# The output product from operands split in a high part and a remainder, with the raw weights resting in taken chunks during the merge

### Which function is being tuned?

```python
    gates = jax.nn.sigmoid(gate_c.reshape(B, T, N_BRANCH, D_MODEL))
    merged = gates[:, :, 0] * att_out + gates[:, :, 1] * rwkv_out
    h = h + merged @ w_out[l]          # (1024, 1024) @ (1024, 1024), float32
    h = h + hierarchical_moe(rmsnorm(h, norm_ffn_g[l]), w_grp[l], b_grp[l], w_exp[l], b_exp[l],
                             e_gate[l], e_up[l], e_down[l])
```

### What was edited?

`w_out` is loaded raw early in the merge, into columns 0 to 1023 of the eight chunks of `cT` whose contents have been split by then. ScalarE rounds it from there into `wout`, two chunks in each of the merge's steps 3 to 6. In route ScalarE writes the high part `msh` of a block, VectorE its remainder `msl` and, once, the remainder `woutl` of the weights. TensorE runs 24 matmuls for each half of a block's product in place of 8. The remainder of block n+2 is made at the start of VectorE's router of block n. The normalised rows move into a chunk of `cT`, and merge goes on with the semaphores of the projection.

```diff
@@ merge
+    ld, wh_done, wl_done, mm = t["w_in_loaded"][0], t["w_high"], t["w_low"], t["chunk_done"]
+    SPENT_LD, SPENT = 16 * (ALL // 2), ALL
...
             for j in range(1, KD):
-                sp.wait_ge(wl_done, j)
+                sp.wait_ge(wl_done, SPENT + j)
                 load_weights_out(j)
                 if j > 1:
                     sp.wait_ge(dn, 2 * (j - 1))
                     load_gates(j)
-            sp.dma_start(t["wout"][:, :, :], d["w_out"].rearrange("l (c p) n -> p (l c) n", p=P)).then_inc(t["wout_loaded"], 16)
+                if j == 1:
+                    wo = d["w_out"].rearrange("l (c p) n -> p (l c) n", p=P)
+                    sp.wait_ge(al_done, 4 * K2)
+                    for k, ch in ((0, CH_Q), (K2, CH_RR)):
+                        sp.dma_start(cT[:, ch:ch + K2, 0:D], wo[:, k:k + K2]).then_inc(t["wout_loaded"], 16)
...
             for j in range(1, KD):
                 high(j)
+                if j == 3:
+                    act.wait_ge(t["wout_loaded"], 32)
+                if j >= 3:
+                    for k in range(2 * (j - 3), min(2 * (j - 2), KD)):
+                        act.activation(t["wout"][:, k], cT[:, source[k], 0:D], ACT.Copy).then_inc(t["wout_high"], 1)
+            act.wait_ge(t["wout_high"], KD)
@@ route
-        ms = sb("ms", [P, 2, KD, P])
+        woutl = sb("wout_low", [P, KD, D], F32R)
+        msh, msl = sb("msh", [P, 2, KD, P], F32R), sb("msl", [P, 2, KD, P], F32R)
...
-        xn = sb("xn2", [P, 2, D])
+        xn = cT[:, CH_K:CH_K + 2, 0:D]
...
             v.wait_ge(ld, 7 * 16)
+            def low(n, u):
+                v.wait_ge(msr, n + 1)
+                v.tensor_tensor(msl[:, u], cT[:, CH_MIX:CH_MIX + KD, bass.ds(P + n * P, P)], msh[:, u].bitcast(F32), ALU.subtract).then_inc(mlo, 1)
...
-            def router(n, link):
+            def router(n, u, link, ahead=True):
+                if ahead:
+                    low(n + 2, u)
                 v.wait_ge(lgd, n + 2)
...
+            low(0, 0)
+            for k in range(KD):
+                v.tensor_tensor(woutl[:, k], cT[:, wout_raw[k], 0:D], wout[:, k].bitcast(F32), ALU.subtract).then_inc(wlo, 1)
+            low(1, 1)
             link = Chain(v, own, 3)
+            v.wait_ge(wlo, KD)
             norm(0, 0, 0, link)
             norm(1, 1, 0, link)
-            router(0, link)
+            router(0, 0, link)
...
                     norm(n + 1, k, i + 1, link)
                     ranks(n - 1, link)
-                    router(n, link)
+                    router(n, (k + 1) % 2, link)
...
-            pe.wait_ge(t["wout_loaded"], 16)
...
+                    c = slice(hf * 512, hf * 512 + 512)
                     for k in range(KD):
-                        last = pe.matmul(ps_h[u][:, hf * 512:hf * 512 + 512], ms[:, u, k], wout[:, k, hf * 512:hf * 512 + 512],
-                                         start=(k == 0), stop=(k == KD - 1))
+                        pe.matmul(ps_h[u][:, c], msh[:, u, k], wout[:, k, c], start=(k == 0), stop=False)
+                    pe.wait_ge(mlo, n + 1)
+                    for k in range(KD):
+                        pe.matmul(ps_h[u][:, c], msl[:, u, k], wout[:, k, c], start=False, stop=False)
+                    for k in range(KD):
+                        if first:
+                            pe.wait_ge(wlo, k + 1)
+                        last = pe.matmul(ps_h[u][:, c], msh[:, u, k], woutl[:, k, c], start=False, stop=(k == KD - 1))
                 last.then_inc(mm, 1)
```

More of the change, by code:

```diff
@@ L281, in project @@
     loaded, stored = t["w_in_loaded"], (gs0, gs1)
+    t["chunk_done"], t["w_high"], t["w_low"] = mm, wh_done, wl_done
     STEPS = ALL // 2
@@ L1113, in merge @@
 def merge(nc, sems, t, d):
-    ld, gl0, gl1, wsp, wh_done, wl_done, ah_done, al_done, mm, gm, dn = sems(*(f"g_{k}" for k in "ld gl0 gl1 wsp wh wl ah al mm gm dn".split()))
+    gl0, gl1, ah_done, al_done, gm, dn = sems(*(f"g_{k}" for k in "gl0 gl1 ah al gm dn".split()))
+    ld, wh_done, wl_done, mm = t["w_in_loaded"][0], t["w_high"], t["w_low"], t["chunk_done"]
+    SPENT_LD, SPENT = 16 * (ALL // 2), ALL
     HALF = SEQ // 2
@@ L1156, in _ @@
             for j in range(KD):
-                pe.wait_ge(wl_done, j + 1)
+                pe.wait_ge(wl_done, SPENT + j + 1)
                 for part in range(2):
@@ L1175, in high @@
             def high(j):
-                act.wait_ge(ld, 32 * (j + 1))
+                act.wait_ge(ld, SPENT_LD + 32 * (j + 1))
                 if j >= 2:
-                    act.wait_ge(mm, 2 * (j - 1))
+                    act.wait_ge(mm, SPENT + 2 * (j - 1))
                 act.activation(wh[:, j % 2], w[:, :, :], ACT.Copy).then_inc(wh_done, 1)
@@ L1192, in low @@
             def low(j):
-                v.wait_ge(wh_done, j + 1)
+                v.wait_ge(wh_done, SPENT + j + 1)
                 v.tensor_tensor(wl[:, j % 2], w[:, :, :], wh[:, j % 2].bitcast(F32), ALU.subtract).then_inc(wl_done, 1)
@@ L1208, in _ @@
                     half = slice(part * HALF, (part + 1) * HALF)
-                    v.wait_ge(mm, n + 1)
+                    v.wait_ge(mm, SPENT + n + 1)
                     for b in range(2):
@@ L1220, in route @@
 def route(nc, sems, t, d):
-    names = "r_ld r_x0 r_x1 r_ms r_mm r_h r_sq r_m r_sd r_xn r_st0 r_st1 r_tp r_xt r_lg r_e r_ex r_oh r_rk r_v"
-    ld, x0, x1, msr, mm, hd, sqd, msd, sdd, xnd, st0, st1, tp, xt, lgd, eg, ex, oh, rk, own = sems(*names.split())
+    names = "r_ld r_x0 r_x1 r_ms r_mm r_h r_sq r_m r_sd r_xn r_st0 r_st1 r_tp r_xt r_lg r_e r_ex r_oh r_rk r_ml r_wl r_v"
+    ld, x0, x1, msr, mm, hd, sqd, msd, sdd, xnd, st0, st1, tp, xt, lgd, eg, ex, oh, rk, mlo, wlo, own = sems(*names.split())
     NV = t["route_count"]
@@ L1229, in route @@
         wout = t["wout"]
+        wout_raw = [CH_Q + k for k in range(KD // 2)] + [CH_RR + k for k in range(KD // 2)]
         wr = sb("w_router", [P, KD, NG + E])
@@ L1287, in stationary @@
                 act.sem_inc(tick, 1)
-                act.activation(ms[:, u], cT[:, CH_MIX:CH_MIX + KD, bass.ds(P + n * P, P)], ACT.Copy).then_inc(msr, 1)
+                act.activation(msh[:, u], cT[:, CH_MIX:CH_MIX + KD, bass.ds(P + n * P, P)], ACT.Copy).then_inc(msr, 1)
             def norm(n, u):
@@ L1385, in ranks @@
                 link(v.tensor_reduce(t["ranks"][:, bass.ds(n, 1), :].rearrange("p a k -> p (a k)"), pr[:, :, :], AX.X, ALU.add))
+            low(0, 0)
+            for k in range(KD):
+                v.tensor_tensor(woutl[:, k], cT[:, wout_raw[k], 0:D], wout[:, k].bitcast(F32), ALU.subtract).then_inc(wlo, 1)
+            low(1, 1)
             link = Chain(v, own, 3)
+            v.wait_ge(wlo, KD)
             norm(0, 0, 0, link)
             norm(1, 1, 0, link)
-            router(0, link)
+            router(0, 0, link)
             base = 3 + link.n
-            with v.Fori(0, STEPS - 1) as i:
+            with v.Fori(0, STEPS - 2) as i:
                 link = Chain(v, own, i * NV + base)
@@ L1397, in _ @@
                     ranks(n - 1, link)
-                    router(n, link)
+                    router(n, (k + 1) % 2, link)
             assert link.n == NV, link.n
-            link = Chain(v, own, (STEPS - 1) * NV + base)
+            link = Chain(v, own, (STEPS - 2) * NV + base)
+            for k in range(2):
+                n = NB - 3 + k
+                norm(n + 1, k, STEPS - 1, link)
+                ranks(n - 1, link)
+                router(n, (k + 1) % 2, link, ahead=(k == 0))
             ranks(NB - 2, link)
-            router(NB - 1, link)
+            router(NB - 1, 1, link, ahead=False)
             ranks(NB - 1, link)
@@ L1412, in _, with product @@
             pe.wait_ge(ld, 7 * 16)
-            pe.wait_ge(t["wout_loaded"], 16)
             pe.wait_ge(own, 3)
-            def product(n, u, turned=True):
+            def product(n, u, turned=True, first=False):
                 pe.wait_ge(msr, n + 1)
@@ L1444, in ranks @@
                 pe.matmul(ps_r[:, E:2 * E], ones[:, :], om[:, :], start=True, stop=True).then_inc(rk, 1)
-            product(0, 0, turned=False)
+            product(0, 0, turned=False, first=True)
             product(1, 1)
@@ L1936, in program @@
                 mix(nc, sems, t, d)
-            t["wout_loaded"], = sems("wout_loaded")
-            with nc.sbuf_tensor("wout", [P, KD, D], F32) as wout:
+            t["wout_loaded"], t["wout_high"] = sems("wout_loaded", "wout_high")
+            with nc.sbuf_tensor("wout", [P, KD, D], F32R) as wout:
                 t["wout"] = wout
```

### What did one profiled run look like?

One profiled execution on the slowest core, in us unless ns is written; L12 is line 12 of the kernel. 1 busy time (PEld: TensorE's weight loads), 2 busy tenths in 40 slices (PEclk: granted clock), 3 DMA queues, 4 the chain that ended last, 5 costly groups with the idle time before them and its releaser, 6 DMA issues. The chain is left out here.

```text
span 1873.2 us, 25372 instructions
## 1 busy us (share of the span) xinstructions
PE 1641.3 (88%) x9196; PEld 1270.4 (68%) x9196; DVE 751.7 (40%) x1369; ACT 609.7 (33%) x1279; POOL 119.1 (6%) x162
## 2 busy tenths in 40 slices
PE   3899999999479999999999998979952999999976
PEld 2899999999368778778788786845531444444432
DVE  3333331110666756756756726413340111121115
ACT  6211111111246566466475453003320111111114
POOL 0000000000010110100100100000003110101002
PEclk9899999999689999999999998989965999999998
DMA  3211112221900000000000004432217899999966
GB/s 115 63 45 48 52 51 78 90 90 56 207 31 17 24 0 24 24 0 24 24 0 24 0 1 144 164 114 81 104 41 225 319 381 361 368 381 365 361 229 249
DMA packets 129877, 232.88 MB, mean 124 GB/s; under 512 B 48544, under 2 KB 94240, under 8 KB 116528
## 3 DMA queue, kind: packets, MB, share of 16 engines
q1 hardware_dynamic: 122416, 207.23, 32.1%
q0 software_dynamic: 7424, 25.18, 3.9%
HBM read 186.21 MB, written 46.17 MB: 124 GB/s over the span
## 5 line engine op out<-in xcount | busy, mean ns | idle before, releaser
L341 PE MATMUL proj_ps<-xh,wh 128*128 128x348 f32 x864 | 279.0, 323 | 7.9 <-DVE wl L390 7.9
L341 PE MATMUL proj_ps<-xh,wl 128*128 128x348 f32 x864 | 278.6, 322 | 0.0
L341 PE MATMUL proj_ps<-xl,wh 128*128 128x348 f32 x864 | 278.1, 322 | 0.0
L1673 PE MATMUL hh_ps<-w_gu,xT 128*128 128x512 f32 x512 | 228.2, 599 | 1.5 <-issue 1.2
L1673 PEld LDWEIGHTS hh_ps<-w_gu,xT 128*128 128x128 f32 x512 | 96.1, 193 | 111.1 <-issue 111.1
L341 PEld LDWEIGHTS proj_ps<-xh,wh 128*128 128x128 f32 x864 | 162.8, 188 | 8.3 <-DVE wl L390 8.3
L390 DVE TENSOR_TENSOR wl<-w_in_sb,wh 128x1024 fp32r<-128x1024 f32 x36 | 44.1, 1226 | 297.7 <-ACT wh L352 297.7
L341 PEld LDWEIGHTS proj_ps<-xl,wh 128*128 128x128 f32 x864 | 163.2, 189 | 0.0
L341 PEld LDWEIGHTS proj_ps<-xh,wl 128*128 128x128 f32 x864 | 162.8, 188 | 0.0
L990 PE MATMUL mix_ps<-T_m,mats 128*128 128x128 f32 x816 | 112.1, 283 | 29.4 <-DVE T_m L797 15.4
L990 PEld LDWEIGHTS mix_ps<-T_m,mats 128*128 128x128 f32 x816 | 99.0, 193 | 42.5 <-DVE T_m L814 15.7
(11 more groups left out here) (303 smaller groups left out, 2708.6 us busy)
## 6 DMA issues: line engine op xcount, KB each, us to landing
w_gu<-in_e_gate SPq DMA_DIRECT2D x32, 1024.0 KB, 6.8
w_gu<-in_e_up SPq DMA_DIRECT2D x32, 1024.0 KB, 10.8
w_dn<-in_e_down SPq DMA_DIRECT2D x32, 1024.0 KB, 13.0
w_in_sb<-in_w_in SPq DMA_DIRECT2D x36, 512.0 KB, 4.0
y_rows<-y SPq DMA_DIRECT2D x32, 512.0 KB, 13.6
bias<-in_c_bias SPq DMA_DIRECT2D x8, 1088.0 KB, 5.0
gates<-raw SPq DMA_DIRECT2D x16, 512.0 KB, 4.9
y_rows<-cT SPq DMA_DIRECT2D x16, 512.0 KB, 6.2
```

The source lines that it names most:

```text
L341: last = pe.matmul(ps[:, u, g, 0:GROUP], a[:, u, k], b[:, k, cols], start=(k == 0 and a is wh and b is xh), stop=(k == KD - 1 and b is xl))
L1673: last = pe.matmul(ps_h[:, u % 2].rearrange("p a f -> p (a f)"), xT[:, u % 2, k], w[:, u, :, k], start=(k == 0), stop=(k == KD - 1))
```

### How fast was the old version?

| what | value |
|---|---|
| time, median of 3 | 1870.46 us (1870.45 to 1871.8) |
| profiled execution | 1874.99 us, span 1873.2 us |
| PE busy | 1641.3 us (88%) |
| DVE, ACT busy | 751.7 us (40%), 609.7 us (33%) |
| line 1425, matmuls of the output product | 256 records, 115.3 us |
| line 1169, matmuls of the merge | 3 x 128 records, 50.7 + 50.4 + 50.3 us |

### Faster or slower?

The edit cost 1.1% of the run time.

| | before | after |
|---|---|---|
| time, median | 1870.68 us (4 runs, 1870.45 to 1871.8) | 1891.47 us (4 runs, 1886.76 to 1892.04) |
| span of the profiled execution | 1873.2 us | 1889.6 us |
| PE busy, DVE busy, ACT busy | 1641.3, 751.7, 609.7 us | 1636.8, 769.3, 617.3 us |

The changed kernel is slower: ratio 1.011, 95% interval 1.0097 to 1.0123, or +20.8 us. The profiled execution of the kernel before took 1874.99 us, 4.3 above its median, so the two spans differ by less (16.4) than the two medians.

A forecast was written before the change was run, and what follows sets the result against it. TensorE sets the pace, but was expected to stall on VectorE's late remainder in six blocks. Terms: 8.5 (six blocks) - 2.5 (block 1) + 0.5 (block 0) + 3.5 (merge) = +10, so 1880.5 us, range 1873 to 1888.

The forecast's parts named there:

- the side: Whole kernel: predicted slower, chance 0.85, against 0.07 for within 0.2% and 0.08 for faster by over 0.2%.
- The split product alone: Output product: three passes, 0.68 us, replace two, 0.86 us, giving 2.9 us a block if TensorE stayed the limit.
- The remainder is ready 7.9 us after the end of the product: Output product: VectorE makes block n+2's remainder only after block n+1's norm and ranks, so TensorE stalls about 3.5 us.
- The step becomes 17.8 us against 16.4: Output product: after the late remainder TensorE has 40 passes (9.0 us) and the turn (0.9) left; six times, +8.5 us.
- The +8.5 itself: Output product: the total loss claimed for six blocks with a period of 17.8 us against 16.4.
- The merge loses 3.5 us: Merge: the 4 MB load leaves ahead of chunk 2's weights, whose remainder comes about 1166.5 against 1163 wanted: +3.5 us.
- Block 0 loses 0.5 us: Output product, block 0: eight weight remainders of 1.22 us each, begun once the constants land, eat the gain: +0.5 us.
- The other side: Remainder ready when asked for and merge's load hidden: seven blocks give back 2.9 us each, about 1850 us; faster: chance 0.08.

### Why the forecast had the side right and the size wrong

The main cause of the 20.8 us is one wait, which made blocks 2 to 7 of the output product 19.9 us longer. In six of the eight blocks TensorE needs the remainder of the block's activations before VectorE has made it, since VectorE makes it behind the norm and the ranks of the block before. With the remainder made ahead of that norm, and nothing else changed, the kernel took 1859.4 us against 1891.5. The wait costs twice: TensorE stands for up to 3.9 us, 20.9 us in all, and the granted clock is low behind it. The clock over these six blocks was 0.86, and 1.00 with the remainder made early.

- *The split product alone would give 2.9 us a block.* Nearly right. With the remainder in time, blocks 2 to 7 took 14.24 us each against 16.76 before, so 2.5, and block 1, whose remainder is early in the changed kernel as well, took 11.94 against 14.49. Three split matmuls, 0.226 us apart, replace two passes of 0.43.
- *The remainder is ready 7.9 us after the end of the product, and the stall is about 3.5 us.* Right: 8.1 us and 3.86 us in the trace of one block, with waits of 2.1 to 3.9 us over the six. The chain was read correctly: sum, square, table load, root, normalised rows, ranks, remainder.
- *The step becomes 17.8 us against 16.4, six times, +8.5.* This is the step that failed. Its term for the 40 matmuls and the turn behind the stall, 9.0 + 0.9 us, has every matmul at the full clock. The trace has the clock at 0.59 in the 6.1 us behind a stall, and this part of the block took 12.8 us (1297.56 to 1310.33). The whole step was 20.08 us against 16.76, together +19.9. When the stall was filled with repeated matmuls, so that the remainder was as late but TensorE was never idle in the wait, the clock stayed at 1.00, the same part took 10.6 us, the step fell to 18.20 and the kernel to 1880.25 us. By the steps, the late remainder cost 18.20 - 14.24 = 3.96 us a block and the lower clock behind it 20.08 - 18.20 = 1.88. Against the kernel before, the delay alone therefore comes to 6 x (18.20 - 16.76) = 8.6 us, and the term left out is 6 x 1.88 = 11.3 us, about the whole gap between the forecast of 1880.5 and the measured 1891.5.
- *The +8.5 itself* agrees with the 8.6 us of the delay in part by luck. The old step was 16.76 us for these six blocks and not 16.4, an average into which the shorter block 1 (14.49) went, and the new one without the clock's share 18.20 and not 17.8, so that two errors of 0.4 cancel.
- *The merge loses 3.5 us to the early 4 MB load.* Right in mechanism, too small in size: the merge grew by 5.1 us, by a wait of 3.1 and, left out once more, 4 us at 0.58 of the clock behind it. With the load issued one chunk later the merge got 2.8 us back and waited 1.0 us for the next chunk.
- *Block 0 loses 0.5 us.* It was unchanged, 16.64 against 16.70. TensorE waited 1.9 us in all for the weight remainders, which uses up most of the 2.5 us that the split form saves in other blocks.
- *The other side, 1850 us if the remainder is ready and the load hidden.* Not reached in the change. With the first condition alone the kernel took 1859.4 us, and its merge was still 4.9 us longer than before (98.19 against 93.30). Both together would come to about 1854.5 by this difference, an estimate that no run tested.

The profile before held a hint of the clock: after TensorE had stood for 12 us, the first matmuls of the output product had half of the full clock (PEclk, third figure from the end).

```profile
1240.18:1244.00 3.82, 3.81 (x5) 1.75 (x6) 0.00 (x0) 0.00 (x0) 0.00 (x0) 0.50 0.25 103
```

### What carries over to other kernels?

When a product is split in a high part and a remainder, ask in which place of the producing engine's program order the remainder stands, not only how long it takes: here the same 1.2 us of VectorE work a block, placed behind the norm and not ahead of it, made the kernel 32 us longer. Price a new stall on TensorE as the delay plus what the next matmuls lose at the lower clock, which was about half as much again here (1.88 on 3.96 us a block). A large load into free space should be checked against the small loads issued right behind it.

### What did the runs show of the hardware that was not expected?

A short wait does not always cost clock. In block 2 both the changed kernel and the one that loads the raw weights one chunk later waited 2.10 us. Their windows right behind that wait, first of the changed kernel:

```profile
1277.57:1282.96 5.39, 5.39 (x17) 4.19 (x17) 3.07 (x22) 0.48 (x3) 0.00 (x0) 0.68 0.71 264
```

and of the kernel with the later load:

```profile
1275.00:1278.80 3.80, 3.72 (x16) 3.06 (x17) 2.83 (x21) 0.49 (x3) 0.00 (x0) 1.00 1.00 374
```

The block took 17.82 us in the one and 16.26 in the other, for the same wait. Both kernels took 19.9 us or more for every later block, behind waits of up to 3.9 us, where the kernel whose stall was filled with repeated matmuls took 18.2 to 18.4. The merge shows the same: behind a wait of 2.6 us for chunk 2's weights that kernel ran on at 1.00 (1166.1 to 1170.0), and the changed kernel, with the same merge, at 0.58 behind 3.1 us. No run here settles what decides it. Whether this is also what spreads the changed kernel's times over 5 us (1886.76 to 1892.04, against 1.4 before) was not tried.

Work added to the busiest engine made the changed kernel faster: with 96 more matmuls ahead of the waits it took 1880.25 us and not 1891.47.
